# Stick-breaking attention by pairs of heads: both heads' pieces in each step, units of four transposes, one half of the array per head

### Which function is being tuned?

```python
def _stick_breaking_attention(q, k, v):
    """q, k, v: (B, H, S, d). A[t,s] = beta[t,s] * prod_{s<j<t} (1 - beta[t,j]), s < t."""
    ...
    def block(args):
        i, qi = args
        q_pos = i * Q_BLOCK + jnp.arange(Q_BLOCK)
        z = jnp.einsum('bhqd,bhkd->bhqk', qi, k).astype(jnp.float32) * inv_sqrt_d
        strict = key_pos[None, :] < q_pos[:, None]
        log_keep = jnp.where(strict, jax.nn.log_sigmoid(-z), 0.0)
        after = lax.cumsum(log_keep, axis=3, reverse=True) - log_keep
        w = jnp.where(strict, jnp.exp(jax.nn.log_sigmoid(z) + after), 0.0)
        return jnp.einsum('bhqk,bhkd->bhqd', w.astype(v.dtype), v)
...
    o_sb = _stick_breaking_attention(heads_sb(q_sb), heads_sb(k_sb), heads_sb(v_sb))
    o_sb = o_sb.transpose(0, 2, 1, 3).reshape(B, S, SB_WIDTH) * jax.nn.silu(g_sb)
```

### Which lines change?

The loop goes by pairs of heads. Each step takes the same piece of both heads: four score matmuls, two sigmoids, two scans. The running product has a buffer for each head of the pair and tile (`prod[e][t]`), the sigmoid's ring grows from 2 to 6 buffers, and the scores use four PSUM banks instead of two. The turned products come in twelve units of four transposes a pair (two key blocks of one query tile, or one key block of both), two units a step, four steps behind the scores, and the matmuls with the values follow one step behind the transposes. Head 0 of the pair writes the lower half of the PSUM partitions and head 1 the upper half, so the three VectorE operations a head (gate, gate, add) become one a pair; the matmul with the block ends is two of 64 columns a pair instead of one of 128 a head. One PSUM bank holds the pair's output instead of two in alternation.

The diff, cut to its core (left out are a wait count of SyncE and the loop of ScalarE over the steps, which follows the same new numbering):

```diff
@@ -54,6 +54,7 @@
 DIRECT = 1
 SUMMED = KD - DIRECT
 VALUE_PARTS = 4
+KEEPS, RING = 6, 4
 PART = NB // VALUE_PARTS
 
 TWO_PI = 2 * np.pi
@@ -137,12 +138,11 @@
         self.cq_junk = tile("cq_junk", [P, OT, QR], 72 * K)
         self.sg = [tile(f"sg{i}", [P, OWN], (124 + i) * K) for i in range(2)]
 
-        self.prod = [tile(f"prod{t}", [P, D * (t + 1)], (96 + 4 * t) * K) for t in range(2)]
-        self.v_ends = tile("v_ends", [P, H, 2, HD], 112 * K)
-        self.steps = tile("steps", [P, OWN], 117 * K)
-        self.kept = [tile(f"kept{i}", [P, 512], (132.5 + 2 * i) * K) for i in range(2)]
-        self.wt = [tile(f"wt{i}", [P, 2, OWN], o * K) for i, o in enumerate((138.5, 140.5, 136.5, 120))]
-        self.om_odd = tile("om_odd", [P, OWN], 118 * K)
+        self.prod = [[tile(f"prod{e}{t}", [P, D * (t + 1)], (96 + 12 * e + 4 * t) * K) for t in range(2)] for e in range(2)]
+        self.v_ends = tile("v_ends", [P, H * HD], 144 * K)
+        self.steps = tile("steps", [P, OWN], 192 * K)
+        self.kept = [tile(f"kept{i}", [P, 512], (132 + 2 * i) * K) for i in range(KEEPS)]
+        self.wt = [tile(f"wt{i}", [P, 2 * OWN], (120 + 2 * i) * K) for i in range(RING)]
         self.mix_hi = [tile("mix_hi0", [P, PAIRS, OWN], 146.5 * K, F32R), tile("mix_hi1", [P, PAIRS, OWN], 138.5 * K, F32R)]
         self.mix_lo = [tile("mix_lo0", [P, PAIRS, OWN], 196 * K, F32R), tile("mix_lo1", [P, PAIRS, OWN], 142.5 * K, F32R)]
         self.om = tile("om", [P, OWN], 150.5 * K)
@@ -1038,26 +1038,35 @@
 
     PIECES = [(1, 3), (1, 2), (0, 1), (1, 1), (0, 0), (1, 0)]
     U = len(PIECES)
-    KEEPS, BANKS, RING, LAG, BEHIND = 2, 4, 4, 2, 2
-    N = H * U
-
-    TURNS_OF = {0: (7, 6), 1: (5, 4), 3: (3, 2), 5: (1, 0)}
-
-    def turns_at(x):
+    N = PAIRS * U
+
+    UNITS = [(14, 15), (12, 13), (10, 11), (8, 9), (7,), (6,), (5,), (4,), (3,), (2,), (1,), (0,)]
+    V = len(UNITS)
+    READY = (0, 0, 1, 1, 3, 3, 3, 3, 5, 5, 5, 5)
+    TURNED = {3: 2, 2: 4, 1: 8, 0: 12}
+    BANKS, BEHIND = 3, 4
+    GATED_AT, HIGH_AT = 9, 12
+
+    def units_at(x):
 
         n = x - BEHIND
-        return [(n // U, i) for i in TURNS_OF.get(n % U, ())] if 0 <= n < N else []
+        return (2 * n, 2 * n + 1) if 0 <= n < N else ()
+
+    def pair_at(x, at):
+        p = (x - at) // U
+        return p if (x - at) % U == 0 and 0 <= p < PAIRS else None
+
+    LAST = (PAIRS - 1) * U + HIGH_AT + 1
 
     with ExitStack() as ctx:
         m = Stage(nc, ctx, "as")
         s_z, s_keep, s_scan = (m.sem(x) for x in ("z", "keep", "scan"))
         s_t, s_wt, s_pv = m.sem("turned"), m.sem("prod_turned"), m.sem("pv")
-        s_odd, s_even = m.sem("om_odd"), m.sem("om_even")
         s_zero, s_steps, s_ends = m.sem("ends_zero"), m.sem("steps"), m.sem("ends")
         s_om, s_mh, s_ml = m.sem("om"), m.sem("mix_hi"), m.sem("mix_lo")
-        z = [m.ps(f"z{i}", [P, W]) for i in range(2)]
-        pt = [m.ps(f"pt{i}", [P, 2, OWN]) for i in range(BANKS)]
-        po = [m.ps(f"po{i}", [P, 512]) for i in range(2)]
+        z = [[m.ps(f"z{i}{e}", [P, W]) for e in range(2)] for i in range(2)]
+        pt = [m.ps(f"pt{i}", [P, 512]) for i in range(BANKS)]
+        po = m.ps("po", [P, 512])
         block = ctx.enter_context(nc.Block())
 
         @block.sync
...
@@ -1087,44 +1096,48 @@
             def keep(n):
                 act.wait_ge(s_z, n + 1)
                 reached(act, s_scan, n + 1 - KEEPS)
-                nc.scalar.activation(mem.kept[n % KEEPS][:], z[n % 2][:], ACT.Sigmoid, scale=-SB_SCALE).then_inc(s_keep, 1)
-
-            def turned_out(h, i):
-                n, lo = h * TURNS + TURNS - 1 - i, 2 * STEP * i
+                nc.scalar.activation(mem.kept[n % KEEPS][:], z[n // 2 % 2][n % 2][:], ACT.Sigmoid,
+                                     scale=-SB_SCALE).then_inc(s_keep, 1)
+
+            def turned_out(n):
+                unit = UNITS[n % V]
+                quarters = 2 * len(unit)
+                lo = STEP * unit[0] - (P if len(unit) == 2 else 0)
                 act.wait_ge(s_t, n + 1)
                 reached(act, s_pv, n + 1 - RING)
-                nc.scalar.activation(mem.wt[n % RING][:, :, lo:OWN], pt[n % BANKS][:, :, lo:OWN], ACT.Copy).then_inc(s_wt, 1)
-
-            def mix_high(h):
-                if h % 2:
-                    act.wait_ge(s_om, h + 1)
-                    nc.scalar.activation(mem.mix_hi[0][:, h // 2, :], mem.om[:], ACT.Copy).then_inc(s_mh, 1)
+                dst, src = (x[:].rearrange("p (a n) -> p a n", a=quarters)[:, :, lo:] for x in (mem.wt[n % RING], pt[n % BANKS]))
+                nc.scalar.activation(dst, src, ACT.Copy).then_inc(s_wt, 1)
+
+            def mix_high(p):
+                act.wait_ge(s_om, p + 1)
+                nc.scalar.activation(mem.mix_hi[0][:, p, :], mem.om[:], ACT.Copy).then_inc(s_mh, 1)
...
         @block.vector
         def _(dve):
             def scan(n):
-                h, u = n // U, n % U
+                (p, u), e = divmod(n // 2, U), n % 2
                 tile, c = PIECES[u]
                 a, b = c * W, (c + 1) * W
-                prod = mem.prod[tile]
+                prod = mem.prod[e][tile]
                 dve.wait_ge(s_keep, n + 1)
 
-                if h > 0:
-                    dve.wait_ge(s_t, TURNS * h - 2 * c)
+                if p > 0:
+                    dve.wait_ge(s_t, V * (p - 1) + TURNED[c])
                 newest = (c == 2 * tile + 1)
                 if not newest:
-                    dve.wait_ge(s_scan, h * U + PIECES.index((tile, c + 1)) + 1)
+                    dve.wait_ge(s_scan, 2 * (p * U + PIECES.index((tile, c + 1))) + e + 1)
                 at = c - 2 * tile
                 masked = at >= 0
                 mask = mem.mask[:, (at * W if masked else 0):(at * W if masked else 0) + W]
@@ -1133,89 +1146,87 @@
                                              1.0 if newest else prod[:, b:b + 1], ALU.mult,
                                              ALU.max if masked else ALU.bypass).then_inc(s_scan, 1)
 
-            def gated(h):
-                rows = slice(h % 2 * HD, (h % 2 + 1) * HD)
-                dve.wait_ge(s_pv, TURNS * (h + 1))
-                nc.vector.tensor_tensor(mem.om_odd[rows, :], po[h % 2][HD:P, 0:OWN], mem.gate[rows, h // 2, :],
-                                        ALU.mult).then_inc(s_odd, 1)
-                reached(dve, s_ml, h // 2)
-                nc.vector.tensor_tensor(mem.om[rows, :], po[h % 2][0:HD, 0:OWN], mem.gate[rows, h // 2, :],
-                                        ALU.mult).then_inc(s_even, 1)
-                dve.wait_ge(s_odd, h + 1)
-                dve.wait_ge(s_even, h + 1)
-                nc.vector.tensor_tensor(mem.om[rows, :], mem.om[rows, :], mem.om_odd[rows, :], ALU.add).then_inc(s_om, 1)
-
-            def mix_low(h):
-                if h % 2:
-                    dve.wait_ge(s_mh, h // 2 + 1)
-                    nc.vector.tensor_tensor(mem.mix_lo[0][:, h // 2, :], mem.om[:],
-                                            mem.mix_hi[0][:, h // 2, :].bitcast(F32), ALU.subtract).then_inc(s_ml, 1)
-
-            for x in range(N + U + BEHIND + 3):
+            def gated(p):
+                dve.wait_ge(s_pv, V * (p + 1))
+                reached(dve, s_ml, p)
+                nc.vector.tensor_tensor(mem.om[:], po[:, 0:OWN], mem.gate[:, p, :], ALU.mult).then_inc(s_om, 1)
+
+            def mix_low(p):
+                dve.wait_ge(s_mh, p + 1)
+                nc.vector.tensor_tensor(mem.mix_lo[0][:, p, :], mem.om[:],
+                                        mem.mix_hi[0][:, p, :].bitcast(F32), ALU.subtract).then_inc(s_ml, 1)
+
+            for x in range(LAST):
                 if x < N:
-                    scan(x)
-                for step, do in ((BEHIND + 1, gated), (BEHIND + 2, mix_low)):
-                    h, at = (x - step) // U - 1, (x - step) % U
-                    if at == 0 and 0 <= h < H:
-                        do(h)
+                    scan(2 * x)
+                p = pair_at(x, GATED_AT)
+                if p is not None:
+                    gated(p)
+                if x < N:
+                    scan(2 * x + 1)
+                p = pair_at(x, HIGH_AT)
+                if p is not None:
+                    mix_low(p)
 
         @block.tensor
         def _(pe):
             def scores(n):
-                h, (tile, c) = n // U, PIECES[n % U]
-                reached(pe, s_keep, n - 1)
+                (p, u), e = divmod(n // 2, U), n % 2
+                h, (tile, c) = 2 * p + e, PIECES[u]
+                out = z[n // 2 % 2][e]
+                reached(pe, s_keep, n - 3)
                 q, keys = slice(tile * P, (tile + 1) * P), mem.kk[:, h, c * W:(c + 1) * W]
-                nc.tensor.matmul(z[n % 2][:], mem.q_hi[:, h, q], keys, start=True, stop=False)
-                nc.tensor.matmul(z[n % 2][:], mem.q_lo[:, h, q], keys, start=False, stop=True).then_inc(s_z, 1)
-
-            def turn(h, i):
-                n, c = h * TURNS + TURNS - 1 - i, i // 2
```

(135 more changed lines are left out.)

### What does the profiler show before the change?

How to read it: one execution, slowest core, us unless ns; L and a number is a source line. 1 busy time by engine, 2 the same in 40 slices (tenths; PEclk the granted TensorE clock), 3 DMA queues, 4 the chain that set the end, 5 groups by cost and what they waited for, 6 DMA issues and landing times. The chain is left out here.

```text
span 664.3 us, 10061 instructions; the slowest of 8 cores (655.6 to 664.3 us)
## 1 busy us (share of the span) xinstructions
PE 585.6 (88%) x3740; PEld 523.2 (79%) x3740; DVE 397.9 (60%) x705; ACT 283.3 (43%) x646; POOL 157.3 (24%) x195
## 2 busy tenths in 40 slices
PE   0598799999999999965898899995999989989886
PEld 0598699998989899965896566663888868988886
DVE  1797863645537273615766587875343326888993
ACT  2233632223323233233632455555255456766740
POOL 1000130313123030433552000000133472443410
PEclk9999899999999999977786788887699996999999
DMA  7998244452616345357664800021403301121111
GB/s 214 316 327 299 71 153 144 141 190 81 222 42 213 123 147 161 110 160 229 187 231 134 249 0 1 17 119 32 117 1 65 64 25 55 42 80 40 41 41 64
DMA packets 36353, 82.21 MB, mean 124 GB/s; under 512 B 4433, under 2 KB 15953, under 8 KB 33616
## 3 DMA queue, kind: packets, MB, share of 16 engines
q1 hardware_dynamic: 36160, 81.53, 38.4%
q10 hardware_dynamic: 144, 0.03, 0.0%
HBM read 65.56 MB, written 13.89 MB: 120 GB/s over the span
## 5 line engine op out<-in xcount | busy, mean ns | idle before, releaser
L659 PE MATMUL ps_pk<-h_hi,w_hi 128*128 128x256 f32 x224 | 64.6, 288 | 2.9 <-DVE kk L525 2.9
L525 DVE TENSOR_TENSOR kk<-ps_pk,kk 64x256 fp32r<-64x256 f32 x64 | 27.1, 423 | 61.8 <-ACT kk L452 60.8
L661 PE MATMUL ps_pk<-h_hi,w_lo 128*128 128x256 f32 x224 | 63.9, 285 | 0.0
L660 PE MATMUL ps_pk<-h_lo,w_hi 128*128 128x256 f32 x224 | 63.8, 285 | 0.0
L1808 PE MATMUL am_z<-qn,km 96*128 96x256 f32 (+7 forms) x256 | 48.5, 322 | 4.1 <-DVE osb L1739 2.5
L1654 ACT ACTIVATE zs<-am_z,rk 128x224 f32<-128x224 f32 (+7 forms) x128 | 40.9, 383 | 22.3 <-PE am_z L1808 21.9
L1132 DVE TENSOR_TENSOR_SCAN prod<-kept,prod,mask 128x512 f32<-128x512 f32 x32 | 40.5, 1277 | 14.4 <-ACT kept L1090 13.2
L1822 PE MATMUL am_po<-e,vm 128*128 128x256 f32 (+15 forms) x256 | 46.8, 312 | 0.9 <-ACT e L1661 0.8
L1090 ACT ACTIVATE kept<-as_z 128x512 f32<-128x512 f32 x48 | 28.3, 598 | 44.1 <-PE as_z L1169 42.1
L659 PEld LDWEIGHTS ps_pk<-h_hi,w_hi 128*128 128x128 f32 x224 | 43.5, 194 | 3.4 <-DVE kk L525 3.2
L1808 PEld LDWEIGHTS am_z<-qn,km 96*128 96x128 f32 x256 | 41.1, 203 | 6.3 <-DVE osb L1739 3.2
(11 more groups left out here) (258 smaller groups left out, 1647.0 us busy)
## 6 DMA issues: line engine op xcount, KB each, us to landing
xt<-in_x_tok SPq DMA_DIRECT2D x16, 512.0 KB, 6.7
ada_w<-in_w_mod SPq DMA_DIRECT2D x8, 1024.0 KB, 21.1
h<-in_xT SPq DMA_DIRECT2D x8, 1024.0 KB, 5.6
ow_raw<-in_w_own SPq DMA_DIRECT2D x12, 512.0 KB, 5.5
w_raw<-in_w_sb SPq DMA_DIRECT2D x8, 512.0 KB, 21.6
v_dram<-v_out SPq DMA_DIRECT2D x16, 256.0 KB, 2.2
c_dram<-c_out SPq DMA_DIRECT2D x16, 256.0 KB, 3.4
dv_dram<-v_out SPq DMA_DIRECT2D x16, 256.0 KB, 2.3
```

What stands on the lines that cost most here:

```text
L659: nc.tensor.matmul(out, mem.w_hi[:, k, cols], hh[:, k, :], start=(k == 0), stop=False)
L660: nc.tensor.matmul(out, mem.w_hi[:, k, cols], hl[:, k, :], start=False, stop=False)
L661: mm = nc.tensor.matmul(out, mem.w_lo[:, k, cols], hh[:, k, :], start=False, stop=(k == KD - 1))
```

### What were the times without the change?

| what | us |
|---|---|
| time, median of 3 (lowest, highest) | 664.28 (662.35, 677.24) |
| the profiled execution's own time | 666.05 |
| its slowest core's span | 664.3 |
| PE busy | 585.6 (88%) |
| DVE busy | 397.9 (60%) |
| ACT busy | 283.3 (43%) |
| POOL busy | 157.3 (24%) |

### Faster or slower?

Run time went down by 3.6%.

| what | before | after |
|---|---|---|
| time, median (lowest, highest), us | 664.5 (662.35, 677.24), 5 runs | 641.18 (638.33, 651.76), 5 runs |
| ratio, 95% interval | | 0.9644 (0.9598 to 0.969) |
| the profiled execution's own time | 666.05 | 638.33 |
| span of its slowest core | 664.3 | 636.6 |
| granted TensorE clock, mean of a core | 0.914 to 0.926 | 0.955 to 0.967 |

The kernel is 3.6% faster, where 1.5% was forecast. The ratio is taken over fast runs, which leaves out two of the five executions of the kernel after: they took 649.68 and 651.76 us, with two cores of each at a mean clock of 0.92. On the slowest cores of the two traces (core 1 before, core 7 after) the stage begins at 359.7 and 361.7 us, lasts 100.6 and 73.0 us, and 204.0 and 201.9 us follow it. The whole difference between these two executions, 27.7 us, lies in this stage; between the medians it is 23.3 us.

The account below looks back on a forecast made before the run. TensorE was taken to bound the changed stage of about 100 us. Savings of 7 (four pairs), 2 (block-end wait), 1.4 (tail wait) and 1 (VectorE end), less 1.5, gave about 10 us: 654 us, range 647 to 661.

Parts of the forecast that it names:

- TensorE is the bound, busy 9.87 of 10 us: In the changed stage, 359.9 to 460 us, TensorE bounds at clock 0.81; VectorE is busy 7.42 us, ScalarE 5.70.
- A pair falls from 22.7 to 20.6 to 21.2 us at 0.81: In the stage's steady part, two heads take less time, which saves 6 to 8 us over four pairs.
- The halved block ends: In each pair, two heads share the array side by side at the block-end matmuls, saving 0.7 us a pair.
- the gaps: Between a pair's pieces of TensorE work, fewer and larger groups save time, put at 0.8 to 1.4 us a pair.
- remainder of 0.4 to 0.7 us a head: In a head's 11.34 us, what is left for waits and switches between kinds of matmul.
- The wait for the block ends, the tail's wait and two VectorE operations, less 1 to 2 for the fill: 3 us: Outside the steady pairs: waits of 2.7 and 1.4 us go, VectorE's end gives 1, scores-only first steps and last copy cost.
- The VectorE operations are off the path: In the stage, 16 fewer VectorE operations, like the fewer, wider ScalarE copies, were held to be off the path.
- The clock was taken as 0.81 on both sides: In the stage, the granted TensorE clock was 0.81 before; the forecast named only a fall to 0.61 as a risk.
- Later stages keep their length: Behind the changed stage, the later stages were to take as long as before.
- The feared way: In the stage, a denser stream gets clock 0.61: 83 us become 110, kernel about 680; slower by over 2% 0.04.

### Why was the prediction right in its direction and too small?

The forecast was 654 us, from about 10 us saved in a stage taken to be bound by TensorE; measured were 641.18 us. The direction was right. Two steps failed: the gain of the new order was sized at 10 us where it is 17 at equal clock, and the clock under the stage was taken to be the same before and after.

**The main cause of the outcome.** In the two traces the stage shrank from 100.6 to 73.0 us. Before the change TensorE waited for scans and changed between kinds of matmul more often; with the slack of four steps, the two sets of running products and the larger groups it runs without a wait. At equal clock this is 17 us at 0.81 (97.8 to 101.7 us before, 83.1 and 84.0 after) and 20 to 25 us at 1.00 (92.9 to 97.4 before, 72.0 to 73.3 after). Much of it is the slack: the kernel before, still by single heads, with nothing more than a second set of running products, four sigmoid buffers and the turns four pieces behind the scores, had a stage of 91.8 to 94.6 us at 0.81, which is 8 of the 17. On cores at the higher clock its spans were 14 us shorter than those of the kernel before, out of 22. The other 11 us of the two traces (84 to 73) are a clock of 1.00 instead of 0.81 under the kernel after. The change did not make this clock, but the kernel before gains only some 5 us of stage from it, and the kernel after 11.

**"TensorE is the bound, busy 9.87 of 10 us": true only in part.** Busy time hides what a change between kinds of matmul costs, since overlapping matmuls count as busy throughout. The test is the clock. With the kernel before run again, four cores had 1.00 and four 0.81 in the same execution, and the 23% faster clock shortened the stage by about 5 of 100 us, while TensorE's wait for the scan rose from 3.2 to 8.2 us. The stage of the kernel after falls by 13% (84 to 73 us); a stage before that TensorE bounds as much would have fallen by some 13 us. So at 0.81 TensorE did most of the bounding, with 3.2 us of waits on scans, and at 1.00 the scans held it back.

**"A pair falls from 22.7 to 20.6 to 21.2 us at 0.81": right mechanism, term too small.** Measured at 0.81: 20.07 us, 10.5 us over four pairs instead of 6 to 8. The halved block ends gave the 0.7 us a pair that were forecast. What was undersized is the gaps, put at 0.8 to 1.4 us a pair: they gave 1.9. Slack alone, with single heads, took two heads from 22.7 to 21.5, so 1.2 is waiting for scans and what follows from it. The other 0.8 is fewer changes between kinds of matmul, 18 a pair instead of 24. The forecast looked for them in its remainder of 0.4 to 0.7 us a head, but they lay inside the times that it had taken for the value matmuls (6.1 us for two heads with slack alone, 5.6 for a pair of the kernel after) and the scores (7.3 and 7.0). Its 3.5 us for the transposes of a head should have been 3.6 by its own 1.2 for eight, and is 3.45 from start to start; that changes nothing. The price was shown apart: with the work of the kernel after cut into twelve more groups a pair took 18.97 instead of 17.2 us at 1.00, 0.15 us a change.

**"The wait for the block ends, the tail's wait and two VectorE operations, less 1 to 2 for the fill: 3 us": too small.** What the stage takes beside its four steady pairs was 100.6 - 90.7 = 9.9 us and is 84.0 - 80.3 = 3.7 us at 0.81, so 6 were saved. The three gains came as forecast: the wait of 2.7 us for the block ends and the 1.4 us for the last scan are gone, and from the last matmul to the next stage it is 2.2 instead of 3.2 us. The 1 to 2 us set against them for the slower start did not show.

**"The VectorE operations are off the path": half right.** With the halves given back to the key blocks, which brings four of the operations back for each pair and the wide ends, the stage was 8 to 9 us longer at 1.00; 2 us of it lie in the tail, where these operations stand between the last matmul and the next stage, and TensorE waited 0.4 to 0.5 us a pair for them. The overlap of the value matmuls, the part one would name first, was hardly lost: the value matmuls took 0.24 us a pair more.

**The clock was taken as 0.81 on both sides: this step failed by omission.** The forecast asked only whether it might fall. In the trace of before all eight cores were at 0.81 from 300 or 320 us on, well ahead of the stage, in code that the change does not touch; in the trace after none was. Two windows of 10 us on the slowest cores, before and then after:

```profile
340.00:350.00 10.00, 10.00 (x77) 10.00 (x77) 4.53 (x5) 3.89 (x9) 6.53 (x5) 0.81 0.60 231
```

```profile
340.00:350.00 10.00, 10.00 (x81) 9.88 (x81) 5.69 (x5) 3.50 (x9) 6.09 (x4) 1.00 0.85 268
```

So part of the 3.6% is which cores were at 0.81. When both kernels were run again on one chip, where some cores of each were at 0.81, the ratio was 0.9825 (0.9772 to 0.9878), 12.7 us, and the kernel after took 650.99 us. The two executions of the first comparison with such cores took 649.68 and 651.76 us. These times lie in the forecast range of 647 to 661, 2 to 4 us below the 654; as the stage alone gained 17 us and not 10, the sum would have come that near partly by luck. What makes a group of cores fall in one execution and not in the next was not tried and stays open.

**"Later stages keep their length": right as far as the traces tell.** Behind the stage came 204.0 us before and 201.9 us after in the two traces. In the repeat on one chip the cores took 197.5 to 203.5 us behind it with the kernel before and 199.9 to 205.2 with the kernel after. Cores 0 to 3 took 3 to 7 us more with the kernel after, those at 1.00 as well as those at 0.81, so the clock does not explain it. Why less is left of the 17 us of stage in the times of whole cores at the lower clock (a median of 659.1 us before, 645.2 after) stays open.

**What the slack is worth inside the new order.** With the units two steps behind the scores instead of four, and all else as after, the stage was 83.0 to 83.4 us instead of 72 to 73 at 1.00, with 8.1 us of waits on the scan. The rival view, that a step of two heads is long enough for two steps to do, falls.

The feared way, a lower clock under a denser stream, did not occur: the kernel after packs its matmuls closer, and on the cores that were at 1.00 ahead of the stage the clock stayed there, but for stretches of 3 to 7 us at 0.50 around the barrier where the stage begins, which the kernel before has too. The 0.61 named for this way is the mean of a window that holds both 0.50 and 0.81.

### What carries over to other kernels?

A busy time of 9.87 in 10 us does not say that an engine alone bounds a stage: compare the stage on cores, or executions, whose clock differs, and see whether its length follows the clock. Where transposes wait on a scan that has to make up for a blocked engine, give them room in buffers first (8 us of the stage here, alone, at 0.81), and then put like matmuls into larger groups (0.15 us for each change saved, at 1.00). A term for what lies between the pieces of work has to be read from the distance between their starts, not from what is left over after adding up. Look at the granted clock of the stages ahead before taking it as a property of the stage.

### What did the runs show of the hardware that had not been expected?

- The granted clock had a level of 0.81, between 0.50 (1.2 GHz) and 1.00 (2.4 GHz). The score matmuls of 512 columns start 0.265 us apart at it and 0.23 at 1.00. The Trainium skill, "TensorE: Matmul & The Clock Gate", section "Seeing it yourself", names a peak-current limit that takes the clock of a whole die to 13/16, 1.95 GHz, under dense matmuls on several of its cores. The level agrees with these traces, the extent does not: in the repeat of the kernel after, cores 2 and 3 had it while cores 0 and 1 stood at 1.00, so there it went by pairs.
- In the traces of the kernel before, its repeat, the repeat of the kernel after and the variant with slack alone, it began at 299 to 301 or at 320 to 321 us and ended between 450 and 483 us, whichever kernel ran, through barriers and the idle time at them, broken only by stretches at 0.50.
- On another chip, in the traces of three variants of the kernel after, the level of 0.81 came in bursts of at most 17 us between about 92 and 362 us, and the stage studied here had 1.00. Where the level falls differed more with the chip and the execution than with the kernel.
- Value matmuls of 64 columns that follow each other in the same half of the array cost little more in a group than matmuls that alternate halves, where the next unit lies in the other half: 1.09 against 1.06 us for a group of four matmuls, 4.96 against 4.72 us for the value matmuls of a pair.
